# A gated embedding tail with tokens on partitions instead of features

**Profile.** The page is one execution under the profiler, slowest core; times in us unless marked ns, Lnnn a source line. Parts: engine busy times, 40 slices in busy tenths (PEclk is TensorE's granted clock), DMA queues, the critical chain, the costliest instruction groups (busy, mean ns, idle before and its releaser), DMA issues.

```text
span 355.8 us, 4808 instructions; the slowest of 8 cores (354.0 to 355.8 us)
## 1 busy us (share of the span) xinstructions
PE 296.4 (83%) x1745; PEld 196.2 (55%) x1745; DVE 206.0 (58%) x635; ACT 87.5 (25%) x192; POOL 102.2 (29%) x118
## 2 busy tenths in 40 slices
PE   8999999999998999764788965979956656658994
PEld 6888989988787898321225621327522212224573
DVE  3663448894131394578864578855598655545515
ACT  3665238435111142101200104000104000000063
POOL 8530000900000033533343233452332433224004
PEclk9999999999999999999899999799999999999998
DMA  7999999968999969999999999999999999999500
GB/s 215 304 319 335 264 331 313 303 206 289 304 337 324 314 160 276 336 341 326 337 323 326 328 336 333 336 332 332 337 335 320 326 338 326 336 313 337 169 2 29
DMA packets 17255, 104.53 MB, mean 294 GB/s; under 512 B 2256, under 2 KB 3408, under 8 KB 5968
## 3 DMA queue, kind: packets, MB, share of 16 engines
q0 software_dynamic: 9504, 67.11, 57.0%
q1 hardware_dynamic: 7728, 37.12, 32.9%
HBM read 103.96 MB, written 0.26 MB: 293 GB/s over the span
## 4 chain that ended last, share of the span: by engine, by line
PE 47%; DMA 28%; DVE 16%; ACT 4%; issue 3%; POOL 1%; DVEq 0%; POOLq 0%; ACTq 0%
DMA expert_row<-uv,expert 25%; PE bank L555 9%; PE bank L523 8%; DVE expert_row L1331 6%; PE bank L794 6%; PE bank L630 4%; DMA expert_row<-uv,last_expert_parts 3%; DVE diag L1336 2%; PE bank L511 2%; PE bank L512 2%; PE bank L513 2%; PE bank L743 2%; DVE hit L1309 2%; ACT gelu L1000 1%; PE bank L642 1%
## 5 line engine op out<-in xcount | busy, mean ns | idle before, releaser
L794 PE MATMUL bank<-expert_row,diag 128*128 128x512 f32 x256 | 127.2, 626 | 51.8 <-DVE diag L1336 51.4
L794 PEld LDWEIGHTS bank<-expert_row,diag 128*128 128x128 f32 x256 | 45.5, 195 | 122.7 <-issue 121.7
L483 POOL DMA_INDIRECT expert_row<-uv,expert x62 | 69.1, 1114 | 130.1 <-PE bank L794 109.2
L1331 DVE SCALAR_TENSOR_TENSOR expert_row<-expert_row,xf 128x1024 f32<-128x1024 f32 x64 | 78.3, 1224 | 44.2 <-DMA expert_row<-uv,expert 42.6
L1000 ACT ACTIVATE gelu<-acts 128x1 f32<-128x1 f32 x64 | 13.0, 203 | 168.7 <-DVE expert_row L1331 168.6
L1336 DVE TENSOR_SCALAR diag<-dup,gelu,gate 128x128 f32<-128x128 f32 x64 | 27.0, 421 | 26.8 <-ACT gelu L1000 26.4
L743 PEld LDWEIGHTS bank<-h_gained_t,w_raw 128*128 128x128 f32 x192 | 22.9, 192 | 3.8 <-issue 3.8
L743 PE MATMUL bank<-h_gained_t,w_raw 128*128 128x64 f32 x192 | 22.6, 272 | 0.0
L511 PE MATMUL bank<-w_high,xg_t_high 128*128 128x256 f32 x64 | 18.4, 288 | 0.0
L512 PE MATMUL bank<-w_low,xg_t_high 128*128 128x256 f32 x64 | 18.1, 283 | 0.0
L513 PE MATMUL bank<-w_high,xg_t_low 128*128 128x256 f32 x64 | 18.1, 283 | 0.0
(11 more groups left out here) (233 smaller groups left out, 400.8 us busy)
## 6 DMA issues: line engine op xcount, KB each, us to landing
w_raw<-weights SPq DMA_DIRECT2D x25, 1024.0 KB, 15.0
x_t_first_weights<-first SPq DMA_DIRECT2D x7, 640.0 KB, 12.2
x_rows<-x SPq DMA_DIRECT2D x4, 512.0 KB, 19.8
w_ple<-w_ple SPq DMA_DIRECT2D x2, 512.0 KB, 13.9
keys_t<-keys_t SPq DMA_DIRECT2D x1, 1024.0 KB, 19.3
expert_row<-uv,expert POOLq DMA_INDIRECT x62, 13.5
gains_x_t_first_weights<-first SPq DMA_DIRECT2D x1, 656.0 KB, 4.2
bias<-bias_near SPq DMA_DIRECT2D x1, 384.0 KB, 15.2
```

What stands on the lines that cost most here:

```text
L483: nc.gpsimd.indirect_dma_start(row[j % RING][:], None, ins["uv"], bass.IndirectOffsetOnAxis(ap=expert[:, j:j + 1], axis=0)).then_inc(s_row ...
L794: last = mm(acc[half][:], diag[j % DIAGS][:], row[j % RING][:, D + half * SEQ:D + (half + 1) * SEQ], start=False, stop=(j == PAIRS - 1))
L1331: V_.scalar_tensor_tensor(out=u, in0=u, scalar=1.0, in1=XF[:], op0=ALU.mult, op1=ALU.mult, accum_out=acts[:, j:j + 1]).then_inc(s_dot, 1)
```

**Old kernel.**

| quantity | value |
|---|---|
| time, median of 3 runs | 358.79 us (358.32 to 359.19) |
| the profiled execution's own time | 357.61 us |
| its span on the slowest core (core 4) | 355.8 us |
| spans of the 8 cores | 354.0 to 355.8 us |
| busy share of the span, TensorE matmul / VectorE / ScalarE / GpSimd | 83% / 58% / 25% / 29% |
| last matmuls of the expert loop end, and the tail begins (core 4) | 339.3 us |

**Task.**

```python
h = h + peer_ffn(rms_norm(h, norm_ffn[i]), ...)      # 64 expert pairs in this kernel's loop
gate = jax.nn.sigmoid(rms_norm(h, norm_ple[i]) @ w_ple_gate[i])
h = h + (p[i] @ w_ple[i]) * gate
return rms_norm(h, final_norm)                        # x / sqrt(mean(x*x) + eps) * gain
```

**Modification.** The gate results stay as they are, with tokens on partitions. The sigmoid reads the bank of each unit directly, with the norm's factor as its scale, so the four copies and the four transposes are gone. The embedding product is computed with tokens on partitions as well. GpSimd copies the two column halves of `H` into `HD`, which lies like the gate results, and the addition reads that. The squares are summed along the free axis by VectorE's accumulator, and four matmuls of one column with `dup` (two identity matrices over each other, twice) add the two partition halves. Root and reciprocal have one column. The final gain has to be spread over partitions: eight small matmuls and a ScalarE copy, in the last round of the expert loop, make it (`gain_final`, `GF`). GpSimd's product with it is four tensor-by-tensor operations instead of eight with a factor for each partition, and the last product is one with a factor for each partition.

```diff
...
-            for d in range(ND):
-                if d % 2 == 0:
-                    pool.wait_ge(s_hf, d // 2 + 1)
-                nc.gpsimd.tensor_scalar(HG[:, d, :], HF[:, d, :], gain_t[:, G_FINAL + d:G_FINAL + d + 1], None, ALU.mult)\
-                    .then_inc(s_hg, 1)
+            pool.wait_ge(*ps.was_read("value"))
+            pool.wait_ge(s_acc_a, 1)
+            pool.wait_ge(s_acc_d, 1)
+            for half in range(2):
+                r = slice(half * CHUNK, (half + 1) * CHUNK)
+                nc.gpsimd.tensor_copy(HD[r], H[r].rearrange("p (u h n) -> p u h n", u=4, h=2)[:, :, half, :]).then_inc(s_hd, 1)
+            pool.wait_ge(*ps.was_read("gain_final"))
+            for k in range(4):
+                pool.wait_ge(s_hf, k + 1)
+                nc.gpsimd.tensor_tensor(HG[:, k, :], HF[:, k, :], GF[:, k, :], ALU.mult).then_inc(s_hg, 1)
...
             def embed():
                 pe.wait_ge(*ps.is_free("value"))
-                for d in range(ND):
+                for u in range(4):
                     for k in range(KE):
-                        last = mm(ps.at("value")[:, d * CHUNK:(d + 1) * CHUNK], w_emb[k][:, d * P:(d + 1) * P], p_t[:, k, :],
-                                  start=(k == 0), stop=(k == KE - 1))
-                last.then_inc(*ps.made("value"))
+                        for half in range(2):
+                            block = slice((2 * u + half) * P, (2 * u + half + 1) * P)
+                            last = mm(ps.at("value")[half * CHUNK:(half + 1) * CHUNK, u * P:(u + 1) * P], p_t[:, k, :],
+                                      w_emb[k][:, block], start=(k == 0), stop=(k == KE - 1))
+                            if u == 3 and k == KE - 1:
+                                last.then_inc(*ps.made("value"))
...
+                    if r == ROUNDS - 1 and i == 2:
+                        pe.wait_ge(*ps.is_free("gain_final"))
+                        for u in range(4):
+                            for half in range(2):
+                                c = G_FINAL + 2 * u + half
+                                last = mm(ps.at("gain_final")[half * CHUNK:(half + 1) * CHUNK, u * P:(u + 1) * P],
+                                          gain_t[:, c:c + 1].broadcast_to([P, CHUNK]), ident[:], start=True, stop=True)
+                                if u == 3:
+                                    last.then_inc(*ps.made("gain_final"))
...
-            def squares(k):
-                if k == 0:
-                    pe.wait_ge(*ps.is_free("final"))
-                pe.wait_ge(s_hs, k + 1)
-                for d in (2 * k, 2 * k + 1):
-                    last = mm(ps.at("final")[:, 0:CHUNK], ones[:, 0:P], HS[:, d, :], start=(d == 0), stop=(d == ND - 1))
-                if k == 3:
-                    last.then_inc(*ps.made("final"))
-
-            def fold_gate(k):
-                fold_t(f"g{k}_t", 9 + k).then_inc(*ps.made(f"g{k}_t"))
-
             pe.wait_ge(s_hgt, 1)
             halves("g0", U_GATE, HT, range(ND // 2))
             pe.wait_ge(s_hgt, 2)
             halves("g0", U_GATE, HT, range(ND // 2, ND))
             halves("g1", U_GATE + 1, HT)
             halves("g2", U_GATE + 2, HT)
-            halves("g3", U_GATE + 3, HT, range(2))
-            fold_gate(0)
-            halves("g3", U_GATE + 3, HT, range(2, 4))
-            fold_gate(1)
-            halves("g3", U_GATE + 3, HT, range(4, 6))
-            fold_gate(2)
-            halves("g3", U_GATE + 3, HT, range(6, 8))
-            fold_gate(3)
+            halves("g3", U_GATE + 3, HT)
+            pe.wait_ge(*ps.is_free("final"))
             for k in range(4):
-                squares(k)
+                pe.wait_ge(s_hs, k + 1)
+                last = mm(ps.at("final")[:, 0:1], dup[:], sums[:, k:k + 1], start=(k == 0), stop=(k == 3))
+            last.then_inc(*ps.made("final"))
...
+                    elif i == 3:
+                        act.wait_ge(*ps.is_full("gain_final"))
+                        A(GF[:].rearrange("p u n -> p (u n)"), ps.at("gain_final")[:], ACT.Copy).then_inc(*ps.read("gain_final"))
...
-            def sigmoid(k):
-                act.wait_ge(*ps.is_full(f"g{k}_t"))
-                if k >= 2:
-                    act.wait_ge(s_hf, k - 1)
-                A(Z[k % 2][:].rearrange("p d t -> p (d t)"), ps.at(f"g{k}_t")[:, 0:P], ACT.Sigmoid)\
-                    .then_inc(*ps.read(f"g{k}_t"))
-
             act.wait_ge(s_rstd, NT + 2)
             for k in range(4):
-                if k == 3:
-                    for earlier in range(3):
-                        sigmoid(earlier)
-                halves(f"g{k}", scale=rstd[:, NT + 1:NT + 2])
-            sigmoid(3)
+                act.wait_ge(*ps.is_full(f"g{k}"))
+                A(Z[:, k, :], ps.at(f"g{k}")[:, 0:P], ACT.Sigmoid, scale=rstd[:, NT + 1:NT + 2]).then_inc(*ps.read(f"g{k}"))
             act.wait_ge(s_table, 3)
             A(table_probe[:], eps[:], ACT.Sqrt).then_inc(s_table, 1)
             act.wait_ge(*ps.is_full("final"))
-            A(final[:], ps.at("final")[:, 0:CHUNK], ACT.Sqrt, scale=1.0 / D, bias=eps[:]).then_inc(*ps.read("final"))
+            A(final[:], ps.at("final")[:, 0:1], ACT.Sqrt, scale=1.0 / D, bias=eps[:]).then_inc(*ps.read("final"))
...
             dve.wait_ge(*ps.was_read("value"))
+            dve.wait_ge(s_hd, 2)
             for k in range(4):
-                mine = slice(2 * k, 2 * k + 2)
-                dve.wait_ge(*ps.was_read(f"g{k}_t"))
-                V_.tensor_tensor(Z[k % 2][:], Z[k % 2][:], value[:, mine, :], ALU.mult).then_inc(s_gm, 1)
+                dve.wait_ge(*ps.was_read(f"g{k}"))
+                V_.tensor_tensor(Z[:, k, :], Z[:, k, :], value[:, k, :], ALU.mult).then_inc(s_gm, 1)
                 dve.wait_ge(s_gm, k + 1)
-                V_.tensor_tensor(HF[:, mine, :], Z[k % 2][:], acc[k // 2][:, k % 2 * P:(k % 2 + 1) * P]
-                                 .rearrange("p (d t) -> p d t", d=2), ALU.add).then_inc(s_hf, 1)
+                V_.tensor_tensor(HF[:, k, :], Z[:, k, :], HD[:, k, :], ALU.add).then_inc(s_hf, 1)
                 dve.wait_ge(s_hf, k + 1)
-                V_.tensor_tensor(HS[:, mine, :], HF[:, mine, :], HF[:, mine, :], ALU.mult).then_inc(s_hs, 1)
+                V_.scalar_tensor_tensor(out=HS[:, k, :], in0=HF[:, k, :], scalar=1.0, in1=HF[:, k, :], op0=ALU.mult, op1=ALU.mult,
+                                        accum_out=sums[:, k:k + 1]).then_inc(s_hs, 1)
             dve.wait_ge(*ps.was_read("final"))
             V_.reciprocal(final[:], final[:]).then_inc(s_final, 1)
             dve.wait_ge(s_final, 1)
-            dve.wait_ge(s_hg, ND)
+            dve.wait_ge(s_hg, 4)
             for half in range(2):
-                mine = slice(half * ND // 2, (half + 1) * ND // 2)
-                V_.tensor_tensor(OT[:, mine, :], HG[:, mine, :], final[:].unsqueeze(1).broadcast_to([P, ND // 2, CHUNK]),
-                                 ALU.mult).then_inc(s_out, 1)
+                mine = slice(2 * half, 2 * half + 2)
+                V_.tensor_scalar(OT[:, mine, :], HG[:, mine, :], final[:], None, ALU.mult).then_inc(s_out, 1)
...
```

More of the change, by code:

```diff
@@ L189, in build @@
     KG, XF = at("gla_k_t", [P, NP, SEQ], b + 8 * KB), at("xf", [P, D], b + 8 * KB)
-    OT = at("out_t", [P, ND, CHUNK], b + 8 * KB)
+    OT = at("out_rows", [P, 4, P], b + 8 * KB)
     L, AT = at("log_part", [P, NP, SEQ], b + 12 * KB), at("gla_scores_t", [P, GLA_HEADS, NT * CHUNK], b + 12 * KB)
@@ L193, in build @@
     G = at("log_gates", [P, NP, SEQ], b + 16 * KB)
-    HF, HG = at("h_final_t", [P, ND, CHUNK], b + 16 * KB), at("h_final_gained_t", [P, ND, CHUNK], b + 18 * KB)
+    HF, HG = at("h_final", [P, 4, P], b + 16 * KB), at("h_final_gained", [P, 4, P], b + 18 * KB)
     c = room(16)
@@ L205, in build @@
     diag = [at(f"diag{j}", [P, P], c + 10 * KB + j * KB // 2) for j in range(DIAGS)]
-    Z = [at(f"ple_gate{j}", [P, 2, CHUNK], c + (8 + j) * KB) for j in range(2)]
-    value = at("ple_value_t", [P, ND, CHUNK], c + 12 * KB)
-    XI, HS = at("x_own_t", [P, ND, CHUNK], c + 14 * KB), at("h_final_squares_t", [P, ND, CHUNK], c + 14 * KB)
+    Z = at("ple_gate", [P, 4, P], c + 8 * KB)
+    value = at("ple_value", [P, 4, P], c + 12 * KB)
+    XI, GF = at("x_own_t", [P, ND, CHUNK], c + 14 * KB), at("gain_final", [P, 4, P], c + 14 * KB)
     w_at = room(8 * SLOTS)
@@ L251, in build @@
     gla_sum, gla_rms, gla_inv = own("gla_sum", [P, NP]), own("gla_rms", [P, NP]), own("gla_inv", [P, NP])
+    HD, HS = at("h_halves", [P, 4, P], cursor[0]), at("h_final_squares", [P, 4, P], cursor[0] + 2 * KB)
     w_emb = [at("w_ple0", [P, D], b + 16 * KB), own("w_ple1", [P, D])]
@@ L256, in build @@
     iota = own("iota", [P, NCAND])
-    final, table_probe = own("final_rstd", [P, CHUNK]), own("table_probe", [P, 1])
+    final, table_probe, sums = own("final_rstd", [P, 1]), own("table_probe", [P, 1]), own("h_final_sums", [P, 4])
     top, idx = own("top", [P, 2, TOPK]), own("top_idx", [P, 2, TOPK], U32)
@@ L270, in build @@
```

(17 more changed lines are left out.)

**Outcome.** Change in run time: -0.53%.

The first timing gave 356.15 us as the median of 17 runs (354.46 to 359.01), against 358.19 us for the kernel before in the same session (355.92 to 360.4). The ratio is 0.9947, with a 95% interval of 0.993 to 0.9963. The profiled execution took 354.46 us. The slowest core's span is 352.7 us, and the eight spans are 349.1 to 352.7 us.

What follows compares the result with a forecast made beforehand. The prediction took the tail, with every step of the last gate unit on the path, to set the end. Its terms summed to 2.65 us, from 358.8 to about 356.15; it forecast 356.1 us, range 355.3 to 357.2.

Steps and rivals of the forecast that it cites:

- The transposes among the last unit's matmuls: Tail, TensorE: three transposes between the matmuls of g3 go, so all 128 end near 347.7 instead of 348.90; 1.2 us.
- The last unit's copy, transpose and handover: Tail, last gate unit: copy out (0.37 us), transpose (about 0.35 with the handover) and a handover go; 0.75 us.
- The sum over partitions by one column: Tail, TensorE: a one-column sum matmul instead of two of 64 gives about 0.2 us.
- The reciprocal: Tail: shrinks from 64 columns (0.55 us) to one (estimated 0.2); 0.35 us less.
- The output product: Tail end: with one factor per partition it gives perhaps 0.15 us.
- The step that failed: Tail: every step of the last gate unit, through ScalarE, TensorE and VectorE in turn, is on the path setting the end.
- The caps: Tail: two things that could limit the gain, the square-root table load and GpSimd's last product.
- The table load: Tail, ScalarE: 1.28 us and a 0.2 probe behind the last sigmoid; root can start near 349.6; costs 0.1 at most.
- GpSimd's last product: Tail: about 0.7 us for 128 columns, 348.8 to 349.5, ahead of the reciprocal's end near 350.2.
- The strongest way to the other side: GpSimd's H copies slow VectorE's gain product, a late gain matmul delays a ring row, or GpSimd's products exceed 2; about 360 us.

**Why the prediction was right, and where it was not.**

**The main cause.** The kernel got faster because the tail behind the expert loop became 2.75 us shorter, 13.87 to 11.12 us in the mean of the eight cores. About 2.0 us of it came because two chains of equal length were cut at once, and about 0.8 us from the shorter steps behind them: sum over partitions, root, reciprocal and output product, with one factor for each partition. Before, TensorE's gate matmuls were held up by three transposes, and VectorE's series of four units could not begin until the first transpose, 8.06 us after the copy of `h`. It then ran back to back to the end of the last squares. The last sigmoid ended at 350.03 us, and VectorE was free for it at about the same moment. With the sigmoids reading the banks, the matmuls run in one stream and VectorE begins at 5.44 us. Moving the transposes of the kernel before to earlier places, so that VectorE started at 6.43 us and TensorE had the same work, gave a ratio of 1.0007 (0.9987 to 1.0026) to the kernel before. Moving them behind the last matmul, which leaves the stream uninterrupted but lets VectorE start only at 9.63 us, made it slower, 1.0052 (1.0035 to 1.0069). Putting back either part into the changed kernel took time back: three transposes of no use among the last matmuls cost 1.23 us of tail, and holding the first sigmoid back until the last unit's matmuls were a quarter through cost 2.22 us with the matmuls still uninterrupted. In that last kernel VectorE started at 7.63 us, and its last squares were done at 11.92 us, 0.19 us later than in the kernel before (11.73): the uninterrupted stream brought nothing up to that point. The 0.8 us of the steps behind the chains is read from the traces; no run takes these steps back one by one.

**The total.** 356.1 us was forecast, 356.15 us measured, in the range of 355.3 to 357.2. That is partly luck: the forecast was 2.65 us less than the 358.79 us known then, the ratio of the same session is 1.9 us less (0.9947), and a second timing of the same kernel gave 3.7 us less (0.9897, 0.9866 to 0.9928). The medians of the two timings differ by 2.0 and 3.1 us. The tail's 2.75 us is 0.9923 and lies between them. The start of the tail differs by up to 3.7 us between cores in one execution (335.30 to 339.02 us), which is large beside the effect. What made the two timings differ was not isolated.

**Term by term,** on core 4 before and core 6 after. The transposes among the last unit's matmuls were put at 1.2 us: 1.24 in the trace. The last unit's copy, transpose and handover were put at 0.75: 0.69 (1.93 less 1.24). This 0.69 has in it that the sigmoid took 0.37 us instead of 0.28, which was not foreseen: it now has the norm's factor as its scale, one for each partition, and ScalarE's copy with the same factor took 0.37 us before. The Trainium skill, "ScalarE: Activation LUTs", section "What ACT_TABLE_LOAD costs", says that each per-partition pointer operand adds about 93 ns to an activation; by that the trace's 0.09 us agrees. The sum over partitions by one column was put at 0.2: 0.28 (2.29 less 2.01). The reciprocal was put at 0.35: 0.40. The output product was put at 0.15: 0.07. Two small gains were in no term: 0.08 between the last sigmoid and the last squares, and 0.04 for the root. Together that is 2.80 us, where the sum had 2.65.

**The step that failed** is the picture that the last unit's way through the engines is the path, and that taking the transposes out of TensorE's stream is in itself worth 1.2 us. VectorE's series was as long in the kernel before, and its own chain of waits showed it: from 347.38 to 351.10 us every piece was VectorE's, but for 0.02 us of issue between them. With the change made and only the first sigmoid held back, the stream was uninterrupted, and the last squares came 0.19 us later than in the kernel before. With the transposes merely moved behind the last matmul the tail was 1.96 us longer. The term came true only because the same change also let the sigmoids start 2.6 us earlier (8.06 to 5.44), which the prediction did not name as a condition.

**The caps.** The table load was called worth 0.1 us at most, and was. After the last sigmoid, the load and the probe end at 349.31 us, and the sum is ready at 349.22. The end of the changed kernel's chain of waits (start us, us, what) has the load in it:

```profile
347.43 0.37 ACT ple_gate L1028
347.80 0.02 issue
347.81 1.28 ACT L1030
349.10 0.01 issue
349.11 0.20 ACT table_probe L1030
349.31 0.22 ACT final_rstd L1032
```

So VectorE and TensorE have in this kernel hardly any more to give between last sigmoid and root; the load is level with them. The same section of the Trainium skill gives about 1,283 ns for the load, and the trace has 1.28 us; it also gives about 1,380 ns for a drain with every switch to another set, and no such time shows here, as the load starts 0.01 us behind the sigmoid and the probe 0.01 us behind the load. GpSimd's last product took 0.56 us, estimated at 0.7, and was not waited for.

**The strongest way to the other side** did not happen. VectorE's gain products beside GpSimd's copies of `h` took 0.41 and 0.42 us, and 0.41 and 0.43 us before. Without the matmuls and the copy that make the gain in the loop the ratio was 0.9904 (0.987 to 0.9938), against 0.9897 with them; no cost shows, though one below the width of those intervals cannot be ruled out by them.

**What to carry to other kernels.**

Before pricing a wait that a change removes, look at what the waiting unit's consumer was doing: if it runs back to back up to the same moment, there are two chains of one length, and shortening one of them alone brings nothing up to the point where they meet. A chain of waits, followed back from the end, shows only one of two equal chains; the idle time in front of the consumer's last piece tells the slack of the other. Results that come out in pieces are best consumed as they come: holding back the first of four pieces here cost more (2.22 us) than three extra transposes on TensorE (1.23 us).

**What was not expected of the hardware.**

**The clock fell within the tail.** In the reordering with the transposes last, TensorE was busy 0.90 of 2 us (344 to 346) and 1.35 of the next 2, and the granted clock was 0.89 in that second stretch and 0.50 from 348.0 to 350.2 us, the lower of the two levels, 1.2 GHz. Seven of the eight cores lost time by it; core 0 did not, and its tail was 0.45 us shorter than core 6's. In the kernel with the first sigmoid held back the last sum's matmul of one column took 0.59 us instead of 0.38 on three of the eight cores, in a stretch granted 0.50; the last large matmul had ended 3.6 us earlier, and only small ones had come between. The changed kernel had 1.00 at that place, 1.5 us behind its last large matmul. The Trainium skill, "TensorE: Matmul & The Clock Gate", Part 1, "What's actually happening", says that the clock is set by how busy the engine has recently been; these traces agree, as the engine was busy in part, and not idle, before the clock fell. So in these two kernels the delay of the final small matmuls cost twice: by itself, and by their lower clock.

**A unit of VectorE got longer, not shorter.** Before, units followed each other by 0.85 to 0.96 us (sums at 347.70, 348.55, 349.43 and 350.39). After, they do by 1.11 us (344.79, 345.90, 347.01), and the product that follows an accumulator read is 0.54 us instead of 0.29, except where VectorE had idled. At the same moments GpSimd multiplies two tensors beside it. Which of the two lengthens it was not separated, but the squares just ahead of that product ran beside GpSimd too (346.23 beside 346.27) and kept their 0.29 us, which speaks rather for the accumulator read. It cost nothing in the changed kernel, where VectorE has time to spare, and about 0.4 us in the one with the first sigmoid held back.
